# Expert outputs summed by an accumulating DMA, the last expert's turn taken out of the loop with one-hot products, slot lists in bf16, last transposes moved

## The diff under test

After each expert but the last, ScalarE writes the gated output rows in f32 to `yrow`, and an indirect DMA of GpSimd adds them to the rows of a DRAM tensor `y_dram` that was zeroed earlier; slots without a token go to 128 rows beyond the tokens. The last expert's turn stands behind the loop as straight code. In it the summed rows are loaded, transposed by TensorE (24 transposes) and added to `xT`; after it the last expert's rows return by the one-hot products as before, into eight separate banks. Slot lists are formed in bf16, with the token number in two parts and the gate in three, which GpSimd forms; VectorE sums the parts. The last gated block's transposes run in the middle of a down unit in place of ahead of it. In the tail three chunks of the embedding run ahead of the one-hot products and five behind them, ahead of the norm (before: four ahead, four behind the norm).

The declarations, the scratch rows, GpSimd and ScalarE:

```diff
+SCAT = (4, 1, 5, 6, 7, 0, 2, 3)
...
-        si, sn = sb("si", [P, 2]), sb("sn", [P, 2])
-        ix = sb("ix", [P, 1], U32)
+        Pm = sb("Pm", [P, 3, P], BF16)
+        PT = sb("PT", [P, T], F32R)
...
         hrow = view(G, pb0, 3 * D, 3)
-        xrow = view(G, pb0 + 3 * D, D)
+        xrow = view(G, FC * T - D, D)
+        yrow = view(G, pb0 - 640, D)
+        yback = view(G, FC * T - 4 * D, 3 * D, 3)
         sgm, gum = view(G, 0, 1024, 2), view(G, 1024, 1024, 2)
...
             last = m * (NE * RND) + (NE - 1) * RND
             for n in range(NRAW, NU):
                 expert(NE - 1, n, last)
+                if n == NBACK - 4:
+                    sp.wait_ge(y_summed, m * (16 * NE) + (64 + 16 * (NE - 1)))
+                    for t in range(3):
+                        r = TS if t == 2 else P
+                        sp.dma_start(yback[0:r, t, :], y_dram[P * t:P * t + r, :]).then_inc(y_back, 16)
...
-            pool.wait_ge(unit_done, Q_MOE)
-            for z in (ysh, ysl):
-                pool.memset(z.bitcast(F32), 0.0).then_inc(consts, 1)
+            pool.wait_ge(unit_done, Q_PROJ + 1)
+            pool.memset(xrow, 0.0).then_inc(consts, 1)
+            pool.wait_ge(consts, NCONST + 2)
+            for t in range(4):
+                r = TS if t == 2 else P
+                a = P * t - (P - TS if t == 3 else 0)
+                pool.dma_start(y_dram[a:a + r, :], xrow[0:r, :]).then_inc(y_summed, 16)
...
+            pool.wait_ge(gate_ready, 1)
+            pool.tensor_copy(gpart[:, :, :, 0], gate[:, :, :]).then_inc(gpart_ready, 1)
+            pool.wait_ge(gpart_ready, 1)
+            pool.tensor_tensor(grest[:, :, :], gate[:, :, :], gpart[:, :, :, 0], ALU.subtract).then_inc(gpart_ready, 1)
+            pool.wait_ge(gpart_ready, 2)
+            pool.tensor_copy(gpart[:, :, :, 1], grest[:, :, :]).then_inc(gpart_ready, 1)
+            pool.wait_ge(gpart_ready, 3)
+            pool.tensor_tensor(gpart[:, :, :, 2], grest[:, :, :], gpart[:, :, :, 1], ALU.subtract).then_inc(gpart_ready, 1)
             pool.wait_ge(rows_stored, 48)
+            pool.wait_ge(y_summed, 64)
             gather_rows(1)
             pool.wait_ge(routed, 1)
             m = pool.value_load(extra[0:1, 0:1], min_val=0, max_val=2)
-            with pool.Fori(0, m * NE + NE) as i:
+            with pool.Fori(0, m * NE + (NE - 1)) as i:
                 pool.wait_ge(gath_done, i * 2 + 2)
                 gather_rows(i + 2)
+                pool.wait_ge(ixs_ready, i + 1)
+                pool.wait_ge(y_ready, i * 2 + 4)
+                pool.sem_inc(fetch_begun, 1)
+                pool.indirect_dma_start(y_dram, bass.IndirectOffsetOnAxis(ixs[:, 0:1], 0), yrow, None,
+                                        compute_op=ALU.add).then_inc(y_summed, 16)
 
...
-                    for n in range(4):
+                    for n in range(3):
                         embedding(n)
+                    table(ACT.Sqrt)
                 squares(k, 0, KC)
+                if layer:
+                    for n in range(3, KC):
+                        embedding(n)
                 if ahead:
...
                     if n == NU - 4:
+                        if not last:
+                            high_x(0, at(2) + 3)
+                            high_x(1, at(2) + 4)
                         high_t(NBK - 1)
-                        high_x(0, i * 2 + 3)
-                        high_x(1, i * 2 + 4)
...
 
-                        act.wait_ge(unit_done, i * NU + (Q_MOE + NU))
+                        act.wait_ge(unit_done, at(NU) + (Q_MOE + NU))
+                        act.wait_ge(gs_ready, at(1) + 1)
+                        if not last:
+                            act.wait_ge(y_summed, at(16) + 64)
                         for hf in range(2):
-                            nc.scalar.activation(ysh[:, 512 * hf:512 * hf + 512], PS[:, 6 + hf, :], ACT.Copy,
-                                                 scale=si[:, 1:2]).then_inc(yh_ready, 1)
-                    hi(Q_MOE + n + NSPL, i * RND)
+                            if last:
+                                nc.scalar.activation(view(ysh, 512 * hf, 512), PS[:, 6 + hf, :], ACT.Copy, scale=gs[:, 0:1]).then_inc(yh_ready, 1)
+                            else:
+                                nc.scalar.activation(yrow[:, 512 * hf:512 * hf + 512], PS[:, 6 + hf, :], ACT.Copy,
+                                                     scale=gs[:, 0:1]).then_inc(y_ready, 1)
+                    hi(Q_MOE + n + NSPL, at(RND))
+
+                turn(lambda k: i * k, False)
+            turn(lambda k: m * (NE * k) + (NE - 1) * k, True)
             end = m * (NE * RND) + (NE - 1) * RND
```

TensorE in the expert stage:

```diff
                 for c in chunks:
-                    if c == KC - 1:
-                        pe.wait_ge(std_ready, 3 * layer + 3)
+                    if c == KC - 1 and not layer:
+                        pe.wait_ge(std_ready, 3)
+                    if layer and c in SCAT[:5]:
+                        pe.wait_ge(x_ready, 4 * KC + SCAT.index(c) + 1)
...
                     last.then_inc(unit_done if c == KC - 1 else part_done, 1)
 
             def gate_phase(layer, k, s, q, r):
                 norm(k)
-                embed(layer, q, r, ORD[4 * layer:])
+                if not layer:
...
-                    last = mm(PS[:, 1, 0:2], Pm[:, t, :], tg[:, t, :], t == 0, t == 2)
+                    last = mm(PS[:, 1, 0:5], Pm[:, t, :], tg[:, t, :], t == 0, t == 2)
                 last.then_inc(slots_done, 1)
...
-                def scatter_next(c):
-
-                    if c == 0:
-                        pe.wait_ge(yl_ready, i * 2 + 2)
-                        pe.wait_ge(PT_ready, i + 1)
-                    else:
-                        pe.wait_ge(y_added, i * KC + c)
-                    scatter(c)
-
+            def turn(at, last):
                 def up(kind, b, h):
...
                     n = POS[kind, b] + h
                     bank = 2 + 2 * (b % 2) + (kind == "u")
                     if kind == "g" and b == 0:
-                        pe.wait_ge(xl_ready, i * 2 + (h + 1))
-                    if kind == "u" and b == 1 and h == 0:
-                        pe.wait_ge(si_ready, i + 1)
+                        pe.wait_ge(xl_ready, at(2) + (h + 1))
                     if kind == "g" and b != 1 and h == 0:
-                        pe.wait_ge(gum_ready, i * NBK + (b + 1 if b == 0 else b))
-                    wh, wl = unit(Q_MOE + n, 4, i * RND)
+                        pe.wait_ge(gum_ready, at(NBK) + (b + 1 if b == 0 else b))
+                    wh, wl = unit(Q_MOE + n, 4, at(RND))
                     for k in range(4):
-                        if 1 <= n < KC and k == 3:
-                            scatter_next(n - 1)
-                        last = mm3(PS[:, bank, :], xgh[:, 4 * h + k, :], xgl[:, 4 * h + k, :], wh[:, k, :], wl[:, k, :],
+                        done = mm3(PS[:, bank, :], xgh[:, 4 * h + k, :], xgl[:, 4 * h + k, :], wh[:, k, :], wl[:, k, :],
                                    h == 0 and k == 0, h == 1 and k == 3)
-                    last.then_inc(unit_done, 1)
+                    done.then_inc(unit_done, 1)
 
                 def transposes(b):
-                    pe.wait_ge(gum_ready, i * NBK + (b + 2))
-                    pe.wait_ge(tl_ready, i * NBK + (b + 1))
...
 
                 def down(b, h):
                     if h == 0:
-                        pe.wait_ge(tl_ready, i * NBK + (b + 2))
-                    wh, wl = unit(Q_MOE + POS["d", b] + h, 2, i * RND)
+                        pe.wait_ge(tl_ready, at(NBK) + (b + 2))
+                    if b == 0 and h == 0:
+                        pe.wait_ge(y_ready, at(2) + 2)
+                    wh, wl = unit(Q_MOE + POS["d", b] + h, 2, at(RND))
                     for f in range(2):
-                        if (b, h, f) == (0, 0, 1):
-                            scatter_next(KC - 1)
+                        if POS["d", b] + h == NU - 4 and f == 1:
+                            transposes(NBK - 1)
                         for hf in range(2):
                             j = 4 * (b % 2) + 2 * h + f
-                            last = mm3(PS[:, 6 + hf, :], gth[:, j, :], gtl[:, j, :], wh[:, f, 512 * hf:512 * hf + 512], wl[:, f, 512 * hf:512 * hf + 512],
+                            done = mm3(PS[:, 6 + hf, :], gth[:, j, :], gtl[:, j, :], wh[:, f, 512 * hf:512 * hf + 512], wl[:, f, 512 * hf:512 * hf + 512],
                                        b == 0 and h == 0 and f == 0, b == NBK - 1 and h == 1 and f == 1)
-                    last.then_inc(unit_done, 1)
+                    done.then_inc(unit_done, 1)
+
+                def earlier(c):
+                    if c == 0:
+                        pe.wait_ge(y_back, 48)
+                    else:
+                        pe.wait_ge(y_added, c)
+                    for t in range(3):
+                        r = TS if t == 2 else P
```

(205 more changed lines are left out.)

19 lines of the change are left out of this document (9 added, 10 removed).

## The computation

```python
def _moe(h, w_router, b_router, w1, w3, w2):
    logits = jnp.einsum('btd,de->bte', h, w_router) + b_router
    vals, idx = lax.top_k(logits, TOP_K)                  # TOP_K = 2
    gates = jax.nn.softmax(vals, axis=-1)
    gate_full = jnp.sum(jax.nn.one_hot(idx, N_EXPERTS) * gates[..., None], axis=-2)
    y = jnp.zeros_like(h)
    for e in range(N_EXPERTS):                            # 8 experts, width 3584
        y = y + gate_full[..., e:e + 1] * _swiglu(h, w1[e], w3[e], w2[e])
    return y
...
x = x + _moe(h, ...)
e_ple = p[i] @ w_ple_proj[i]
gate = jax.nn.sigmoid(_rmsnorm(x, g_ple[i]) @ w_ple_gate[i])
x = x + gate * e_ple                                      # then the final _rmsnorm
```

## Baseline

| what | value |
|---|---|
| time, median of 3 runs | 1591.49 us (1588.2 to 1591.54) |
| the profiled execution | 1590.9 us, span 1589.2 us |
| granted TensorE clock, mean | 0.987 |
| TensorE busy | 1533.3 us (96%) |
| VectorE busy | 1211.4 us (76%) |
| ScalarE busy | 1013.0 us (64%) |
| GpSimd busy | 28.5 us (2%) |
| chain that ended last | TensorE 91%, VectorE 4%, issue 2% |
| DMA | 431.18 MB, mean 271 GB/s over the span |

### Its profile

One profiled execution on the slowest core, in us unless ns is written; L12 is line 12 of the kernel. 1 busy time (PEld: TensorE's weight loads), 2 busy tenths in 40 slices (PEclk: granted clock), 3 DMA queues, 4 the chain that ended last, 5 costly groups with the idle time before them and its releaser, 6 DMA issues.

```text
span 1589.2 us, 23592 instructions
## 1 busy us (share of the span) xinstructions
PE 1533.3 (96%) x8120; PEld 1335.1 (84%) x8120; DVE 1211.4 (76%) x1474; ACT 1013.0 (64%) x1289; POOL 28.5 (2%) x54
## 2 busy tenths in 40 slices
PE   5999999998999799999999999999999999999987
PEld 5999999998978588888888888888888888888867
DVE  7434435466663599999999999899899999999874
ACT  5433334354563477777777777777777777777763
POOL 2000000010000000000000000000000000000000
PEclk9999999999999799999999999999999999999999
DMA  8343443432400499999999999999999999999910
GB/s 333 133 159 137 154 149 143 159 122 102 176 27 27 186 358 376 347 352 378 363 359 371 369 352 366 369 358 363 367 356 371 379 336 376 378 337 371 383 75 33
DMA packets 65066, 431.18 MB, mean 271 GB/s; under 512 B 8275, under 2 KB 11987, under 8 KB 13952
## 3 DMA queue, kind: packets, MB, share of 16 engines
q1 hardware_dynamic: 63216, 425.46, 70.8%
q0 software_dynamic: 1392, 4.90, 0.9%
q10 hardware_dynamic: 416, 0.26, 0.1%
HBM read 427.33 MB, written 3.27 MB: 271 GB/s over the span
## 4 chain that ended last, share of the span: by engine, by line
PE 91%; DVE 4%; issue 2%; ACT 1%; DMA 0%; POOL 0%; ACTq 0%; DVEq 0%; POOLq 0%
PE PS L632 89%; PE PS L942 1%; DVE s_Sl L1002 1%; DVE s_rstd L1011 1%; DVE s_hT L1024 1%; DVE s_Al L1007 1%; ACT s_Sh L385 1%; PE PS L826 0%; DVE s_G L1302 0%; DMA s_G<-rows_dram,s_ix 0%; ACT s_std L402 0%; DMA rows_dram<-s_G 0%; ACT s_G L587 0%; POOL s_G L314 0%; DVE s_xT L1283 0%
## 5 line engine op out<-in xcount | busy, mean ns | idle before, releaser
L1002 DVE TENSOR_TENSOR s_Sl<-s_raw,s_Sh 128x1024 fp32r<-128x1024 f32 x796 | 937.6, 1222 | 200.7 <-ACT s_Sh L385 197.0
L385 ACT ACTIVATE s_Sh<-s_raw 128x1024 fp32r<-128x1024 f32 x798 | 801.0, 1054 | 262.2 <-PE PS L632 260.1
L632 PE MATMUL PS<-s_Sh,s_Ah 128*128 128x512 f32 x1344 | 530.2, 394 | 0.7 <-DVE s_Al L1007 0.7
L632 PE MATMUL PS<-s_Sh,s_Al 128*128 128x512 f32 x1344 | 524.9, 391 | 0.0
L632 PE MATMUL PS<-s_Sl,s_Ah 128*128 128x512 f32 x1344 | 524.8, 390 | 0.0
L632 PE MATMUL PS<-s_Ah,s_Sh 128*128 128x320 f32 x1008 | 316.2, 314 | 13.5 <-DVE s_Al L1007 12.3
L632 PE MATMUL PS<-s_Al,s_Sh 128*128 128x320 f32 x1008 | 313.5, 311 | 0.0
L632 PE MATMUL PS<-s_Ah,s_Sl 128*128 128x320 f32 x1008 | 313.5, 311 | 0.0
L632 PEld LDWEIGHTS PS<-s_Sh,s_Al 128*128 128x128 f32 x1344 | 252.7, 188 | 54.3
L632 PEld LDWEIGHTS PS<-s_Sh,s_Ah 128*128 128x128 f32 x1344 | 253.3, 188 | 50.2 <-issue 1.1
L632 PEld LDWEIGHTS PS<-s_Sl,s_Ah 128*128 128x128 f32 x1344 | 253.1, 188 | 49.0
(11 more groups left out here) (164 smaller groups left out, 733.0 us busy)
## 6 DMA issues: line engine op xcount, KB each, us to landing
s_raw<-in_w_moe SPq DMA_DIRECT2D x336, 1024.0 KB, 4.9
s_raw<-in_w_trunk SPq DMA_DIRECT2D x63, 1024.0 KB, 4.8
s_xT<-in_xT SPq DMA_DIRECT2D x2, 640.0 KB, 10.4
out_yT<-s_hT SPq DMA_DIRECT2D x4, 320.0 KB, 2.4
s_G<-in_x_rows SPq DMA_DIRECT2D x2, 512.0 KB, 4.9
rows_dram<-s_G SPq DMA_DIRECT2D x2, 512.0 KB, 2.9
s_pT<-in_pT SPq DMA_DIRECT2D x2, 320.0 KB, 10.9
s_G<-in_g_rows SPq DMA_DIRECT2D x1, 512.0 KB, 4.2
```

The costliest lines, as they stand in the source:

```text
L385: nc.scalar.activation(Sh[:, q % NSPL, o:o + UNIT // 2], raw[:, q % NRAW, o:o + UNIT // 2], ACT.Copy).then_inc(hi_ready, 1)
L632: return nc.tensor.matmul(out, w, m, start=start, stop=stop, **kw)
L1002: last = nc.vector.tensor_tensor(Sl[:, q % NSPL, o:o + UNIT // 2], raw[:, q % NRAW, o:o + UNIT // 2], Sh[:, q % NSPL, o:o + UNIT // 2].bit ...
```

## Forecast, written ahead of the run

TensorE was taken to bound the expert stage; savings less added work came to about 24 us, cut by 2 us for weight traffic to 22 us, giving 1569.5 us, between 1563 and 1577.

## Measured

New time over old: 1.0124, so slower.

| | before | after |
|---|---|---|
| time, median | 1589.85 us (4 runs) | 1609.07 us (1608.26 to 1611.38, 4 runs) |
| span of the profiled execution | 1589.2 us | 1609.6 us |
| granted TensorE clock, mean | 0.987 | 0.971 |
| first product of the experts to the output of the seventh | 861.4 us | 832.9 us |
| output of the seventh to output of the eighth | 122.7 us | 171.4 us |

The ratio of the times is 1.0124, with a 95% interval of 1.0112 to 1.0136: slower by 19.2 us. The last three lines are read from the timelines: TensorE's first expert product starts at 538.73 us before and 540.40 after, ScalarE takes the seventh output from PSUM at 1400.11 and 1373.25 us, and the eighth at 1522.77 and 1544.63 us. The first seven experts gain 28.5 us, the last one loses 48.7 us; the start is 1.7 us later and the tail 1.5 us shorter, which makes the 20.4 us by which the spans differ.

A forecast was written before the change was run, and what follows sets the result against it.

The forecast's parts named there:

- 24 transposes to bring back the summed rows: Last expert's turn: transposes on TensorE returning the earlier experts' summed rows, an added cost of about 3 us.
- The pairs of one-hot products: One-hot return of expert rows: 128 of 144 products go, at 0.15 us each on TensorE, saving 18.8 us.
- the slot products: Slot lists: six matmuls over 0.73 us become three in bf16 and leave the last turn, saving about 3 us.
- The wait of 0.71 us before the last transposes: Once per expert: half a weight unit, about 1.4 us, now runs ahead of it, saving some 5.7 us.
- The tail: After the experts: about level, with fewer bank waits but five embedding chunks no longer filling the gap behind the norm.
- The cap on the gain: Weight traffic: the DMA side needs 119.5 to 121 us per expert against TensorE's 119.2, taking 2 us off the gain.
- The gate chain: GpSimd splits the gates before the first gather, adding about 1 us beyond the present slack.
- The rival named for the other side: Read-modify-write transfers and last-turn instruction fetches hold up weight units over 3.5 us per expert; about 1600 us; slower 0.03.

## Review

### Why the prediction was wrong

The forecast was 1569.5 us, between 1563 and 1577; measured were 1609.07 us.

**The main cause.** In the last turn the summed rows of the first seven experts return in eight chunks of three transposes. TensorE must wait for one addition of VectorE before each chunk but the first, and VectorE's program puts that addition behind the split of a weight unit whose buffer TensorE frees only by finishing the unit just before. So each chunk costs a full pass through ScalarE and VectorE, 3.9 us of idle TensorE, 27.5 us in seven waits; and the clock granted to TensorE is halved after each, so that the transposes and the unit behind them take 6.4 in place of 3.5 us. With the addition alone moved one step earlier in VectorE's program the kernel took 1566.46 us, 42.6 us less and 1.4% under the kernel before.

**The step that failed** was the price of what the change adds to the last turn: "24 transposes to bring back the summed rows, about 3 us". That counted what TensorE does and not what it waits for, although the diff shows a wait for `y_added` ahead of each chunk, and in VectorE's loop an addition whose index is one behind the step that it stands in. TensorE's index has no such lag: it transposes chunk `c` ahead of unit `NBACK + c`, and VectorE adds it in step `NBACK + c + 1`, behind the split that can start only when unit `NBACK + c` is done. In the kernel before both indices were one behind, so the one-hot products inside unit `n` were added in step `n`, behind a split that needed only unit `n - 1`, and it did no harm. The change moved TensorE's side and not VectorE's. With the transposes inside the unit and the addition earlier no wait is left and the kernel took 1562.67 us; against it the last turn lost 48.2 us (171.38 less 123.13 us). The forecast was missed by less, 39.6 us, since without waits the kernel came out 6.8 us below it, just under the range: 2 us of that are the cap below, and some 2 us the kernel before, at 1591.49 us when the forecast was made and 1589.2 us in the later runs.

**The size of the transposes was off, too.** With no wait at all the 24 transposes cost 5.2 us in place of 3: with them the last turn took 123.13 us, with them and the additions left out 117.92 us. Beside the 0.51 us that three transposes occupy, the product behind them starts 0.34 us before the next one, where within a unit products stand 0.23 us apart.

**The clock was not in the sum.** The prediction had no term for a granted clock that falls. The row of the windows for 1455 to 1458 us shows 0.50, that is 1.2 GHz, with TensorE busy all the time; before it, TensorE had idled for 3.94 us, and before that idle time the clock had been at 1.00 from 560 to 1448 us. With the seven waits filled by transposes the clock stayed at 1.00 (2.4 GHz) and the last turn was 19.1 us shorter, though TensorE had more to do and the chain through the other engines was kept. The Trainium skill ("TensorE: Matmul & The Clock Gate", section "HAM oscillation — how this bites in real kernels") describes such a cycle for waits on a DMA, in which each stretch of compute starts cold again; this trace agrees, with VectorE in the place of the DMA. The Trainium skill says on the same page, in "Part 4: PE-mode transpose", that the full clock doesn't engage for transposes; here 4.1 us of filling transposes stood in every 7.5 us at a granted clock of 1.00, and for such a mix the measurement decides. A stretch of transposes alone was not run.

**What was right.** The loop gained as argued: a turn fell from 122.67 to 118.60 us. The pairs of one-hot products account for 2.35 us of it (16 at 0.147), and the slot products for 0.51, where the forecast's "about 3 us" comes to 0.4 a turn. The wait of 0.71 us before the last transposes accounts for 0.9 us: with the gather's transposes ahead of them they held TensorE's products up for 2.16 us before (1386.74 to 1388.90), and for 0.79 and 0.35 us after, where products stand between the two and the second stop costs some 0.1 us more. 0.3 us are left without a name. Over the seven turns of the loop the 4.07 us a turn make 28.5 us. The tail stayed about level, 1.5 us shorter.

**The cap on the gain was not there.** The prediction took 2 us off, because the queues' time per turn, 118 us, and the accumulating transfer would need 119.5 to 121 us against TensorE's 119.2 us. (By its own figures that is 0.3 to 1.8 us a turn, 2 to 13 us over seven turns; it took the low end.) The transfer did take twice the gather, 3.1 us a turn, and the shares did reach 100% of it, but the loop's turn is 118.60 us and TensorE without a gap. The 42 units of weights were 94.9% of a turn of 123 us before, 116.7 us, and are 96.2% of 119 us after, 114.5 us: the time that the queues show as busy is not a fixed amount of work. Nor were the weights late: each of a turn's 42 transfers was issued only after a wait for a free buffer, 90.6 us of the turn in all (94.7 us before). Whether anything more would have fitted was not tried.

**The gate chain.** The forecast gave the split of the gates on GpSimd about 1 us. Its four steps end at 529.4 us (the last begins at 529.16 and takes 0.24), and the slot list is ready at 531.25 us, just before the rows for the first gather have landed at 531.4 us; the gather's issue begins 1.1 us after that, where it was 0.7 us before the change. That makes at most 0.4 us; whether it belongs to this chain or to the new wait for the zeroed rows was not tried. Most of the 1.7 us by which the experts begin later stands already at the router's logits (524.02 against 523.05 us).

**The rival named for the other side** was the read-modify-write transfers and the instruction fetches of the separate last turn, at 1600 us. The side was right and the reason wrong: with the returned transposes and additions left out, and the transfers and the separate turn kept, the last turn took 117.92 us. That 1600 us lies nearer to 1609.07 us than the forecast does is luck.

### What to carry to other kernels

Where one engine waits for another once per step, read at which place of the other's program the awaited instruction stands, and what that engine must wait for ahead of it: here one step in a loop index was worth 42.6 us of 1609, while all the work that the change saved was worth 28.5. Seven waits of 3.9 us on TensorE were paid twice, 27.5 us in idle time and some 19 us in the clock that followed, and waits of under 1 us only once; look at the granted clock of a short stretch. And move work to a place that has a unit of slack on both sides: between two units a wait of VectorE's length shows, inside one it did not.

### What the runs showed of the hardware

- The granted clock stayed at 1.00 through waits of 0.6 and 0.9 us on TensorE, and was 0.50 after waits of 3.9 us, with each of seven such waits in a row: behind the seventh, TensorE's products stood 0.43 us apart again, as behind the first. In the idle time itself the rows show 0.99 (1449.1 to 1452.9 us) and 0.96 (1459.5 to 1463.2 us).
- An indirect DMA that adds 128 rows of 4 KB to DRAM took 2.6% of the engines' time in a turn of 119 us, about 3.1 us, where the gather of as many rows took 1.2% of 123 us, 1.5 us; from issue to landing it took 6.1 to 10.4 us, median 6.7, against 4.8 to 8.6, median 5.0.
- The weights' share of the queues' time gave way: 44 MB took 116.7 us of it in a turn of 123 us and 114.5 us in one of 119 us, at 365 and 380 GB/s in all, and in neither did ScalarE or TensorE wait for a weight.
